# Output projection of a two-layer hybrid decoder by rows of a head group, with three groups turned and projected ahead of the fourth

### What is the reference?

```python
# each layer; B, S, D = 1, 512, 1024; four head groups of 256 output channels
o = jnp.stack([o_a, o_b, o_c, o_d], axis=2)          # (B, S, 4, 256)
o = rms_norm(o, out_norm.reshape(4, 256)).reshape(B, S, 1024)
x = x + o @ w_out                                    # (1024, 1024)
x = x + hier_moe(rms_norm(x, ffn_norm))              # 32 experts, top 2
# o_d (latent attention): q and k are normed per head, then rotated
q = rms_norm(q, q_g)                                 # (B, S, 4, 96)
k = rms_norm(k, k_g)
q = jnp.concatenate([q[..., :64], rope(q[..., 64:], cos, sin)], axis=-1)
k = jnp.concatenate([k[..., :64], rope(k[..., 64:], cos, sin)], axis=-1)
```

### Which lines change?

`w_out` is loaded and turned by contiguous rows: chunk `k` is channels `128k` to `128k + 127`, so chunks 0 to 5 hold groups A, B and C, and chunks 6 and 7 hold D. TensorE turns chunks 0 to 5 once the three groups are scaled, runs six of eight steps for three half tiles in three banks, turns chunks 6 and 7 inside them once D is scaled, and then runs the last two steps of the three. The other five half tiles go as before. The squares of group C are summed two tiles a round, from one round earlier, and their mean is made four rounds earlier. VectorE takes its turned chunks between the steps of D's scale. The gain of the norm is loaded as eight more rows beside `cpos` and turned with it. GpSimd's scale of the three groups, and its two multiplications of D's queries and keys, are issued per tile of 128 tokens.

```diff
--- before.py
+++ after.py
@@ -135,11 +135,12 @@
         gs = arena[:, at_gs:at_xo].rearrange("p (h n) -> p h n", h=4)
         xo = arena[:, at_xo:at_xo + NT * D]
         relx = sb("relx", [BUCKETS + 1, 8])
-        g_attn, g_out, g_ffn = sb("g_attn", [P, KC]), sb("g_out", [P, KC]), sb("g_ffn", [P, KC])
+        g_attn, g_ffn = sb("g_attn", [P, KC]), sb("g_ffn", [P, KC])
         g64 = sb("g64", [P, 6])
         g_lq, g_lkv, g_qk = sb("g_lq", [MQK, 2]), sb("g_lkv", [KVR, 1]), sb("g_qk", [P, 2, MQK])
         sink, nsink = sb("sink", [P, 4]), sb("nsink", [P, 4])
-        cpos, cposT = sb("cpos", [CMP_L, P]), sb("cposT", [P, CMP_L])
+        cpos, cposT = sb("cpos", [CMP_L + KC, P]), sb("cposT", [P, CMP_L + KC])
+        g_out = cposT[:, CMP_L:]
         w_cmp2 = sb("w_cmp2", [P, 2, HD])
         rbias, w_rt = sb("rbias", [P, 36]), sb("w_rt", [P, KC, 36])
         ss, rs, rsx = sb("ss", [P, 64]), sb("rs", [P, 64]), sb("rsx", [P, NT])
@@ -208,7 +209,7 @@
         hidden = [heads[WROWS[c], SL_D + 13, 0:CMP_H] for c in range(2)]
         otmp = sq[:, 1024:1536].rearrange("p (t s c) -> p t s c", t=NT, s=2)
         prc = sq[:, 1536:2048].rearrange("p (t h n) -> p t h n", h=4, t=NT)
-        gsq = [sq[:, 2816 + i * 256:3072 + i * 256] for i in range(2)]
+        gsq = [sq[:, 2048 + i * 256:2304 + i * 256] for i in range(NT)]
 
         xe = [b[0:S, i:i + D] for b, i in ((hT, 0), (hT, D), (hT, 3 * D), (sq, D))]
         xeT = [hT[:, 2048 + i * T:2048 + (i + 1) * T].rearrange("p (k s) -> p k s", k=KC) for i in range(2)]
@@ -276,7 +277,7 @@
             def of(name):
                 return a[name][bass.ds(l, 1)]
             return [
-                (g_out[:, :], of("out_norm").rearrange("o (p k) -> p (o k)", k=KC)),
+                (cpos[CMP_L:, :], of("out_norm").rearrange("o (k p) -> (o k) p", k=KC)),
                 *[(g64[r, c:c + 1], src.rearrange("o p -> p o")) for c, src in enumerate(
                     [of("swa_q_norm"), of("swa_k_norm"), of("nsa_q_norm")] + [of("nsa_k_norm")[:, i] for i in range(3)]) for r in HALVES],
                 (g_lq[:, :], of("mla_q_lat_norm").rearrange("o (p k) -> p (o k)", k=2)),
@@ -284,8 +285,8 @@
                 (g_qk[:, 0, :], of("mla_q_norm").broadcast_to([P, MQK])),
                 (g_qk[:, 1, :], of("mla_k_norm").broadcast_to([P, MQK])),
                 (sink[:, :], of("swa_sinks").broadcast_to([P, 4])),
-                (cpos[:, 0:HD], of("nsa_cmp_pos")[:, 0].rearrange("o l d -> (o l) d")),
-                (cpos[:, HD:], of("nsa_cmp_pos")[:, 1].rearrange("o l d -> (o l) d")),
+                (cpos[0:CMP_L, 0:HD], of("nsa_cmp_pos")[:, 0].rearrange("o l d -> (o l) d")),
+                (cpos[0:CMP_L, HD:], of("nsa_cmp_pos")[:, 1].rearrange("o l d -> (o l) d")),
                 (w_cmp2[:, :, :], of("nsa_cmp_w2").rearrange("o c f d -> f (o c) d")),
                 (rbias[:, 0:NGRP], of("moe_b_group").broadcast_to([P, NGRP])),
                 (rbias[:, NGRP:], of("moe_b_expert").broadcast_to([P, NE])),
@@ -397,7 +398,7 @@
         def head_of(kind, p, side):
             return 2 * p + side if kind in ("A", "D") else p + 2 * side
         R_GRP_A, R_GRP_B, R_GRP_C = [last(ends_pair, U) for U in (2 * NT - 1, 4 * NT - 1, NRD - 2 * NT - 1)]
-        GROUP_SUMS = ((R_GRP_A + 5, 2), (R_GRP_B + 5, 4), (R_GRP_C + 4, 10))
+        GROUP_SUMS = ((R_GRP_A + 5, 2), (R_GRP_B + 5, 4), (R_GRP_C + 3, 10))
         U_SUMD = 2 * NT
         U_CMPT = 2 * NT - 1
 
@@ -476,7 +477,7 @@
                 for c in range(2):
                     load(w1[c * HD:(c + 1) * HD], a["nsa_cmp_w1"][bass.ds(l, 1), c].rearrange("o l d f -> d (o l) f"), "w1_in")
                 sp.wait_ge(s_["pv"], at("pv", upto(has_values, R_GRP_C, 1)))
-                load(w_o, a["w_out"][bass.ds(l, 1)].rearrange("o (p k) n -> p (o k) n", k=KC), "wout_in")
+                load(w_o, a["w_out"][bass.ds(l, 1)].rearrange("o (k p) n -> p (o k) n", k=KC), "wout_in")
 
                 def gate_up_of(e):
                     return [a[n][bass.ds(l, 1), bass.ds(e, 1)].rearrange("a b (p k) f -> p (a b k) f", k=KC)
@@ -605,7 +606,7 @@
                 pe.wait_ge(s_["ev_dve"], at("ev_dve", G_POS[1]))
                 project(0, NT - 1)
                 pe.wait_ge(params_pre, ALL_PARAMS * l + ALL_PARAMS)
-                transposes([cpos[:, :]], P, G_POS[0], 0, kp=CMP_L)
+                transposes([cpos[:, :]], P, G_POS[0], 0, kp=CMP_L + KC)
 
                 def head_groups(c):
                     pe.wait_ge(s_["pj_ev_act"], at("pj_ev_act", 2 * c + 2))
@@ -763,12 +764,35 @@
                         after(nc.tensor.transpose(ps[:, 7, 0:NCMP], kcmp[:, :, :].rearrange("n h d -> n (h d)"), con[0:NCMP, C_ID:C_ID + NCMP]), "cmpT_mm")
 
                 pe.wait_ge(s_["og_rdy"], at("og_rdy", 1))
-                pe.wait_ge(s_["o_rdy"], at("o_rdy", 1))
-                for k in range(KC):
-                    transposes([xoc[:, t, k::KC] for t in range(NT)], P, G_O[k % 2] + k // 2, k % 2, step=k // 2)
-                pe.wait_ge(s_["ev_act"], at("ev_act", G_H[0]))
-                pe.wait_ge(s_["ev_dve"], at("ev_dve", G_H[1]))
+
+                def turn_out(k):
+                    transposes([xoc[:, t, k * P:(k + 1) * P] for t in range(NT)], P, G_O[k % 2] + k // 2, k % 2, step=k // 2)
+
+                def taken(k):
+                    ev = ("ev_act", "ev_dve")[k % 2]
+                    pe.wait_ge(s_[ev], at(ev, G_O[k % 2] + k // 2 + 1))
+
+                def project_out(j, ks):
+                    for k in ks:
+                        ins = mm(ps[:, j % 3, :], hTc[:, k, j // 2 * P:(j // 2 + 1) * P], w_o[:, k, j % 2 * 512:(j % 2 + 1) * 512], start=k == 0, stop=k == KC - 1)
+                    return ins
+                for k in range(6):
+                    if k == 3:
+                        pe.wait_ge(s_["head_out"], at("head_out", pairs_upto(NRD - 1)))
+                    turn_out(k)
+                pe.wait_ge(s_["logits"], at("logits", upto(plain, NRD - 1)))
                 pe.wait_ge(s_["wout_in"], at("wout_in", 16))
+                for j in range(3):
+                    for k in range(6):
+                        if j == 0:
+                            taken(k)
+                        project_out(j, [k])
+                    if j == 1:
+                        pe.wait_ge(s_["o_rdy"], at("o_rdy", 1))
+                        turn_out(6)
+                        turn_out(7)
+                taken(6)
+                taken(7)
 
                 def route_logits(t):
 
@@ -780,9 +804,7 @@
                 for j in range(2 * NT):
                     if j >= 3:
                         pe.wait_ge(s_["wo_ev"], at("wo_ev", j - 2))
-                    for k in range(KC):
-                        ins = mm(ps[:, j % 3, :], hTc[:, k, j // 2 * P:(j // 2 + 1) * P], w_o[:, k, j % 2 * 512:(j % 2 + 1) * 512], start=k == 0, stop=k == KC - 1)
-                    after(ins, "wo_mm")
+                    after(project_out(j, range(KC) if j >= 3 else (6, 7)), "wo_mm")
                     if j >= 2 and j % 2 == 0:
                         pe.wait_ge(s_["wo_ev"], at("wo_ev", j))
                         turn_tile(j // 2 - 1, G_H)
@@ -943,7 +965,7 @@
                         after(ins, "pj_ev_act")
                     if c == 0:
                         act.wait_ge(params_pre, ALL_PARAMS * l + ALL_PARAMS)
-                        copy_out(G_POS[0], cposT[:, :], ps[:, 4, 0:CMP_L])
+                        copy_out(G_POS[0], cposT[:, :], ps[:, 4, 0:CMP_L + KC])
                         if l == 0:
                             act.wait_ge(bias_out, 16)
                     if c in NORMED or c == 6:
@@ -1044,16 +1066,18 @@
                         act.wait_ge(s_["up_ev_dve"], at("up_ev_dve", NT))
                         after(A(dsq[U], dqk[U], ACT.Square), "dsq_rdy")
                     for g, (U0, done) in enumerate(GROUP_SUMS):
-                        if U0 <= U < U0 + NT:
-                            if U == U0:
-                                act.wait_ge(s_["head_out"], at("head_out", done))
-                            ins = sum_group(U - U0, g, gsq[U % 2])
-                            if g == 2 and U == U0 + NT - 1:
-                                after(ins, "sum_rdy")
+                        tiles = range(2 * (U - U0), 2 * (U - U0) + 2) if g == 2 else range(U - U0, U - U0 + 1)
+                        for t in tiles:
+                            if 0 <= t < NT:
+                                if t == 0:
+                                    act.wait_ge(s_["head_out"], at("head_out", done))
+                                ins = sum_group(t, g, gsq[t])
+                                if g == 2 and t == NT - 1:
+                                    after(ins, "sum_rdy")
 
                 act.wait_ge(s_["head_out"], at("head_out", pairs_upto(NRD - 1)))
                 for t in range(NT):
-                    ins = sum_group(t, 3, hT[:, 3 * T + t * 256:3 * T + (t + 1) * 256])
+                    ins = sum_group(t, 3, gsq[t])
```

(23 more changed lines are left out.)

### What did one profiled run look like?

The page is one execution under the profiler, slowest core; times in us unless marked ns, Lnnn a source line. Parts: engine busy times, 40 slices in busy tenths (PEclk is TensorE's granted clock), DMA queues, the critical chain, the costliest instruction groups (busy, mean ns, idle before and its releaser), DMA issues.

```text
span 1386.9 us, 17531 instructions
## 1 busy us (share of the span) xinstructions
PE 1177.2 (85%) x6878; PEld 697.2 (50%) x6878; DVE 436.8 (31%) x1019; ACT 316.4 (23%) x923; POOL 241.9 (17%) x219
## 2 busy tenths in 40 slices
PE   7999978886967997788699999888789499988882
PEld 4555555554544554444355556455545355544441
DVE  1012158742133221111130212786421522211123
ACT  3111057672220000000021101676621100000000
POOL 2011003402002332212110200051200122222210
PEclk9999999998977999999989999999989599999997
DMA  7313200035066999999751250000621779999995
GB/s 252 115 45 111 39 1 1 1 155 239 31 247 218 374 380 393 389 383 395 279 184 68 92 104 0 1 2 1 280 114 42 298 282 388 386 378 395 391 366 197
DMA packets 84319, 278.12 MB, mean 201 GB/s; under 512 B 20095, under 2 KB 42623, under 8 KB 66572
## 3 DMA queue, kind: packets, MB, share of 16 engines
q1 hardware_dynamic: 71052, 249.12, 48.4%
q0 software_dynamic: 11456, 21.58, 4.8%
q10 hardware_dynamic: 1728, 6.29, 1.2%
HBM read 271.12 MB, written 23.11 MB: 212 GB/s over the span
## 4 chain that ended last, share of the span: by engine, by line
PE 60%; DMA 17%; SPq 7%; DVE 6%; ACT 4%; issue 4%; POOL 1%; ACTq 0%; POOLq 0%; DVEq 0%
PE ps L588 21%; DMA arena<-in_moe_w_up 14%; PE ps L822 10%; PE ps L784 8%; SPq L466 7%; PE ps L834 3%; PE ps L814 3%; PE ps L710 2%; PE ps L692 2%; PE ps L725 2%; ACT hT L893 2%; DVE arena L1284 2%; PE ps L560 2%; ACT arena L893 2%; PE ps L778 1%
## 5 line engine op out<-in xcount | busy, mean ns | idle before, releaser
L822 PE MATMUL ps<-arena,hT 128*64 128x256 f32 x2048 | 276.0, 404 | 52.9 <-DMA arena<-in_moe_w_up 51.1
L588 PE MATMUL ps<-arena,hT 128*128 128x384 f32 (+1 forms) x896 | 292.8, 487 | 1.9 <-DMA arena<-in_w_in 1.7
L588 PEld LDWEIGHTS ps<-arena,hT 128*128 128x128 f32 x896 | 170.2, 192 | 116.0 <-issue 5.1
L822 PEld LDWEIGHTS ps<-arena,hT 128*64 128x64 f32 x2048 | 138.6, 142 | 162.0 <-DMA arena<-in_moe_w_up 81.2
L893 ACT ACTIVATE sq<-ps 128x128 f32<-128x128 f32 x128 | 35.6, 278 | 503.9 <-PE ps L828 280.0
L1575 POOL DMA_INDIRECT expert_out<-sq,to_row x64 | 64.9, 1014 | 362.3 <-DVE sq L1476 322.4
L1465 DVE TENSOR_TENSOR hT<-ps,g_ffn 128x512 f32<-128x512 f32 x66 | 45.6, 692 | 259.2 <-PE ps L814 259.2
L834 PE MATMUL ps<-arena,sq 128*64 128x512 f32 x512 | 120.8, 592 | 0.9 <-ACT sq L893 0.9
L784 PE MATMUL ps<-arena,hT 128*128 128x512 f32 x256 | 112.3, 594 | 1.8 <-ACT hT L893 1.8
L893 ACT ACTIVATE arena<-ps 128x512 f32<-128x512 f32 (+4 forms) x234 | 91.4, 437 | 41.4 <-PE ps L655 12.4
L1515 POOL TENSOR_TENSOR rs<-ss,neghalf 128x8 f32<-128x8 f32 (+4 forms) x14 | 36.9, 2637 | 327.8 <-DVE ss L1117 327.8
(11 more groups left out here) (213 smaller groups left out, 1076.0 us busy)
## 6 DMA issues: line engine op xcount, KB each, us to landing
arena<-in_moe_w_gate SPq DMA_DIRECT2D x64, 1024.0 KB, 21.8
arena<-in_moe_w_up SPq DMA_DIRECT2D x64, 1024.0 KB, 26.4
arena<-in_moe_w_down SPq DMA_DIRECT2D x64, 1024.0 KB, 25.5
arena<-in_w_in SPq DMA_DIRECT2D x12, 1536.0 KB, 8.0
arena<-in_w_out SPq DMA_DIRECT2D x2, 4096.0 KB, 13.4
arena<-expert_out SPq DMA_DIRECT2D x8, 1024.0 KB, 7.9
arena<-in_nsa_cmp_w SPq DMA_DIRECT2D x4, 1024.0 KB, 14.8
expert_in<-arena ACTq DMA_DIRECT2D x8, 512.0 KB, 2.8
```

Source lines behind the costliest of these rows:

```text
L588: ins = mm(ps[:, t, 0:n], hTc[:, k, t * P:(t + 1) * P], win[c % 2][:, k, 0:n], start=k == 0, stop=k == KC - 1)
L822: ins = mm(ps[c * S:(c + 1) * S, 2 + s % 2, 0:FH].rearrange("p (g f) -> p g f", g=2), xeT[s % 2][:, k, :], ring_gu[s % NRING][:, :, k, c * ...
```

### How long did it take before?

| what | before |
|---|---|
| median of 3 runs | 1389.69 us |
| the profiled execution | 1388.69 us, span 1386.9 us |
| mean granted TensorE clock | 0.944 |
| busy: PE, PEld | 1177.2 us (85%), 697.2 us (50%) |
| busy: DVE, ACT, POOL | 436.8 us (31%), 316.4 us (23%), 241.9 us (17%) |
| `w_out` load, issue to landing | 13.4 us |
| share of the chain that ended last, PE L784 | 8% |

### What did the forecast say?

The prediction took a serial chain, not an engine's throughput, as the bound where the change acts. About 10 us a layer, 20 us in two, plus 0.5 us a layer for the rotary part, gave 1369 us, range 1361 to 1377.

### Did it help?

The edit saved 1.7% of the run time.

| | before | after |
|---|---|---|
| median | 1390.13 us (4 runs, 1389.3 to 1394.33) | 1368.11 us (4 runs, 1363.07 to 1371.36) |
| the profiled execution, its span | 1388.69, 1386.9 us | 1371.36, 1369.6 us |
| ratio, 95% interval | | 0.9834 [0.9801, 0.9867] |

A forecast was written before the change was run, and what follows sets the result against it.

The forecast's parts named there:

- a serial chain: End of the last pair: GpSimd's 5.31 us scale and a 4.19 us VectorE operation end at 321.8; output turns start at 327.25.
- The sum: Last turn back to third half tile's end: done at 344.0 instead of 354.2, 10 us a layer, 20 us in two.
- ScalarE's first copy: TensorE's turning of chunks 0 to 5, from 317.6, is held by this copy until about 321.3 us.
- the two layers' later work: Work behind the projection follows on triggers, so it should move rigidly.
- The way to slower: TensorE's clock stays at 0.50 through early steps: 18 steps take 31 us, each layer loses 6, 1402 us; slower 0.05.
- The rotary part: Rotary multiplications by tile shorten a 3.26 us VectorE stall on the chain; counted as 0.5 us a layer.
- fixed time: Each split of a rotary multiplication costs about 1 us, from 0.74 us for 256 columns against 2.76 for 1536.

### Why was the prediction right?

Predicted were 1369 us and a range of 1361 to 1377; measured were 1368.11 us. The agreement within 1 us is in part luck, since the four runs spread from 1363.07 to 1371.36 us; the stretch where the change acts is the better witness.

**What the kernel was bound by.** The prediction said that a serial chain set the time where the change acts: GpSimd scaled three groups in 5.31 us, held a small VectorE operation of the last pair for 4.19 us, and TensorE stood still for 9.66 us. This held. With only the sums moved ahead, so that GpSimd was done before the last pair, the operation took 0.17 us and the stretch from the last turn back (TensorE turning the last pair's outputs to tokens on partitions) to the fourth half tile (the tail) fell from 38.18 to 34.65 us. With only GpSimd's work cut into tiles, VectorE was held for 0.35 and 1.47 us instead, and the tail was 35.55. Beside GpSimd's multiplications VectorE's small operations were held: a TENSOR_SCALAR (4.19 us instead of 0.17) and a TENSOR_TENSOR with two inputs in SBUF (3.26 instead of 0.17) end within 0.03 us of GpSimd's instruction, while a RECIPROCAL beside GpSimd takes its usual 0.20 us. The Trainium skill, "SBUF — State Buffer", section "SBUF: two separate sides", says that whichever of the two starts first has the shared ports for its whole instruction, against a VectorE operation in a two-port mode, or against one with two SBUF inputs where GpSimd's reads SBUF. By that rule, the trace agrees for the multiplications, down to the stall that shrinks to one piece of GpSimd's when that is cut in four. It does not agree for GpSimd's power, which reads SBUF too: VectorE's operations beside it were not held, and there the measurement decides. In the kernel before (timeline of all engines), inside the 5.44 us of one power:

```profile
231.88 5.44 POOL L1515 TENSOR_TENSOR rs<-ss,neghalf 128x32 f32<-128x32 f32 x1 [22.46 <-DVE ss L1117]
...
236.35 0.17 DVE L1252 TENSOR_SCALAR mrow<-mrow 128x8 f32<-128x8 f32 x1
236.55 0.42 DVE L1253 TENSOR_TENSOR hT<-hT,mrow 128x248 f32<-128x248 f32 x1
236.89 0.16 DVE L1305 TENSOR_TENSOR den<-den,esink 128x8 f32<-128x8 f32 x1
```

Why the power holds nothing and the multiplication does, no run here shows.

**The sum.** The prediction put the first projection step run ahead of group D 5.4 us behind the start of the last turn back, and the end of the third half tile 10.2 us sooner than before. Measured were 5.35 us, and a tail shorter by 10.47 us in layer 0 and 10.28 in layer 1: 20.75 us in all. This is the main cause of the 22.0 us: TensorE no longer stands still for 9.66 us a layer behind GpSimd's scale and group D's, but turns and projects the three scaled groups in that time. The terms fit too: TensorE waited for ScalarE's first copy until 4.26 us behind the start of the last turn back (about 4.4 foretold), and the two layers' later work kept its length (from the fourth half tile of layer 0 to the first chunk of 64 instructions in layer 1 369.07 us before, 369.22 after; from the fourth half tile of layer 1 to the end 348.91 and 349.67). The runs divide the gain, in the two layers:

| part of the change | tail of the kernel with it | gain over the row above |
|---|---|---|
| none | 38.18, 37.99 us | |
| sums of group C early | 34.65, 34.61 us | 3.53, 3.38 |
| and `w_out` by rows of a group: six chunks turned before D is scaled; GpSimd by tile | 32.61, 32.95 us | 2.04, 1.66 |
| and six steps of one half tile ahead | 28.89, 28.89 us | 3.72, 4.06 |
| and six steps of all three half tiles ahead | 27.71, 27.71 us | 1.18, 1.18 |

So the steps run ahead are about half of it, and they had to be only few: with one half tile's six steps ahead the kernel took 1368.58 us, with the three half tiles' 1368.11. They can't hide more than the wait, and group D's outputs were scaled at 324.79 us, 0.84 us after the first early step began; what is left to hide behind that is turning and copying chunks 6 and 7.

**A misjudged part, which the sum did not need.** Before the run with the early steps taken away I expected a loss of 2.1 us a layer; it was 4.90 and 5.24. What I had left out was the clock. Without early steps TensorE idled three times for 0.94 to 1.65 us between short bursts of turns, the granted clock fell from 1.00 (2.4 GHz) to 0.54, mostly the lower level of 1.2 GHz, and turning two chunks took 1.94 us instead of 1.04 and the next 48 instructions 22.39 instead of 20.84. Three steps of 2.58 us whose sums are thrown away, put into the gap, restored 1.04 and 20.84 us and shortened the tail by 1.15 us although they are pure extra work: this shows that 2.45 us of what the early steps give in layer 0 is the clock that they keep up. Against the kernel before the clock counts for less, 1.00 us in the 32 turns, since the projection steps ran at 1.00 there too.

**The way to slower.** The prediction's strongest one was that TensorE waits in short pieces and stays at the low clock through the early steps (31 us for 18 steps instead of 15.6, in all 1402 us). It did not happen: the granted clock was 1.00 from 319.2 to 345.4 us. Short waits can bring the clock down, as the run without early steps shows, but there they cost 2.45 us and not 15: the clock was 0.74 over the first 6.1 us of dense matmuls and 1.00 behind them.

**The rotary part.** The prediction counted 0.5 us a layer for issuing GpSimd's multiplications of group D's queries and keys by tile: a stall of 3.26 us shortened, against about 1 us of fixed time for each split. The fixed time was mis-sized. The stall went to 0.51 us; each split cost 0.42 us, since four instructions of 384 columns take 3.18 us where one of 1536 took 2.76. The chain then follows GpSimd itself (in layer 1 of the kernel after, its multiplications of 3.19 and 3.88 us stand in the chain), so only about 0.9 us a layer is left, by the shortest of such stretches with whole and with split instructions (86.95 and 86.04 us). The split is worth nothing in the tail once the sums are early: with whole instructions the tail is 27.72 us, with split ones 27.71, while the split alone, with late sums, gave 2.63 and 1.45 us.

### What carries over to other kernels?

Look first at what a late chain waits for at the join, and start the feeders earlier: moving group C's sums ahead, a small edit, gave a third of the gain. Work run ahead paid here up to the length of the wait and not in proportion to its amount, and it paid once more where it kept TensorE from idling in short pieces. Cutting a long GpSimd instruction in pieces helped only while it could still overlap a VectorE operation that somebody waits for (2.63 us with late sums, nothing with early ones); moving it out of the way helped more (3.53 us).

### What was not expected of the hardware?

- Idle gaps of 1.65, 1.10 and 0.94 us with short bursts of turns between them brought the granted clock from 1.00 to 0.54; one gap of 1.65 us, or one of 0.94 behind 5.2 us of dense steps and 0.9 of turns, left it at 1.00.
- Turns alone bring the clock up: in the kernel before it was 0.50 in the idle stretch ahead of the 32 turns and 1.00 over the last of them (331.2 to 332.2 us), with no other matmul between.
- A GpSimd multiplication held small VectorE operations to its end (4.19 and 3.26 us instead of 0.17); GpSimd's power, 5.44 us long, held none (0.16 and 0.17 us).
- Splitting a GpSimd TENSOR_TENSOR of 1536 columns in four cost 0.42 us in all (3.18 against 2.76), 0.14 us for each instruction added; one of 3072 columns cost 0.43 (5.74 against 5.31).
- The same 64 matmul instructions of the last input chunk took 21.04 us in the kernel after and 19.57 in the one with no step run ahead, at a granted clock of 0.93 and 1.00, with the same program in front of them.
